# Encoder block with expert retrieval: transpositions instead of products with the identity, first searches read from PSUM, expert numbers without casts, two sums on TensorE

## The diff under test

Four things are changed. The rows of h and of the GLA heads are turned by `transpose` in place of a matmul with the identity. GpSimd's sums are kept for pairs 0 and 3; for pairs 5 and 6 PE multiplies the three tiles of probabilities with ones, and the load of the sub-keys, which stood between the sums, follows them. The first eight of each side are searched in PSUM, and the copy of the scores to SBUF is made ahead of the second eight. The index arithmetic reads the unsigned integers of the searches directly, and the last operation writes the expert numbers as integers.

```diff
-POOL_SUMS = (0, 3, 5, 6)
+POOL_SUMS = (0, 3)
...
             for n, a in enumerate(POOL_SUMS):
-                if n == 2:
-                    pool.wait_ge(s_tile_done, M_AB[2] + 1)
-                    pool.dma_start(late[:, 4096:6144], sub_keys).then_inc(s_late_tables, 16)
                 pool.wait_ge(s_counted, a + 1)
...
+            pool.wait_ge(s_tile_done, M_AB[2] + 1)
+            pool.dma_start(late[:, 4096:6144], sub_keys).then_inc(s_late_tables, 16)
...
                 for t in range(DVT):
-                    last = nc.tensor.matmul(psum[:, bank_of(M_GV[b][0]), 256 + P * t:256 + P * (t + 1)], rows[:, P * t:P * (t + 1)], idn,
-                                            start=True, stop=True)
+                    last = nc.tensor.transpose(psum[:, bank_of(M_GV[b][0]), 256 + P * t:256 + P * (t + 1)], rows[:, P * t:P * (t + 1)], idn)
...
-                    last = nc.tensor.matmul(psum[:, 6 + i, P * f:P * (f + 1)], h_rows[:, c:c + P], idn, start=True, stop=True)
+                    last = nc.tensor.transpose(psum[:, 6 + i, P * f:P * (f + 1)], h_rows[:, c:c + P], idn)
...
-                link(nc.vector.tensor_copy(place_f[:, :, c8], place_2[:, :, c8]))
                 by_place = [P, 2, EIGHT, n]
-                link(nc.vector.tensor_tensor(picked[:, :, c8, 0:n], place_f[:, :, c8].unsqueeze(3).broadcast_to(by_place),
+                link(nc.vector.tensor_tensor(picked[:, :, c8, 0:n], place_2[:, :, c8].unsqueeze(3).broadcast_to(by_place),
                                              count_up[:, 0:n].unsqueeze(1).unsqueeze(1).broadcast_to(by_place), ALU.is_equal))
-                link(nc.vector.tensor_tensor(picked[:, :, c8, 0:n], picked[:, :, c8, 0:n], idx_f[:, :, 0:n].unsqueeze(2).broadcast_to(by_place), ALU.mult))
+                link(nc.vector.tensor_tensor(picked[:, :, c8, 0:n], picked[:, :, c8, 0:n], idx[:, :, 0:n].unsqueeze(2).broadcast_to(by_place), ALU.mult))
                 link(nc.vector.tensor_reduce(sel[:, :, c8], picked[:, :, c8, 0:n], AX.X, ALU.add))
-                link(nc.vector.scalar_tensor_tensor(out=expert_f[:, c8], in0=sel[:, 0, c8], scalar=float(NKEYS), in1=sel[:, 1, c8], op0=ALU.mult, op1=ALU.add))
-                nc.vector.tensor_copy(experts[:, TOPK * b + EIGHT * c:TOPK * b + EIGHT * (c + 1)], expert_f[:, c8]).then_inc(s_experts, 1)
+                nc.vector.scalar_tensor_tensor(out=experts[:, TOPK * b + EIGHT * c:TOPK * b + EIGHT * (c + 1)], in0=sel[:, 0, c8], scalar=float(NKEYS),
+                                               in1=sel[:, 1, c8], op0=ALU.mult, op1=ALU.add).then_inc(s_experts, 1)
...
                 dve.wait_ge(s_key_scores, b + 1)
-                nc.vector.tensor_copy(tk_in.rearrange("p c k -> p (c k)"), psum[:, 5, 256 * (b % 2):256 * (b % 2) + 256]).then_inc(s_key_taken, 1)
-                dve.wait_ge(s_key_taken, b + 1)
+                scored = psum[:, 5, 256 * (b % 2):256 * (b % 2) + 256].rearrange("p (c k) -> p c k", c=2)
+                best_eight([(scored[:, c], tk_cut[:, c], val[:, c], idx[:, c]) for c in range(2)])
                 searches = [(tk_in[:, c], tk_cut[:, c], val[:, c], idx[:, c]) for c in range(2)]
-                best_eight(searches)
-                link.mark(nc.vector.tensor_copy(idx_f[:, :, 0:EIGHT], idx[:, :, 0:EIGHT]))
...
                     inverse(psum[:, 4, BLOCK - 1:BLOCK], D, r2, s_n2_inverse)
+                nc.vector.tensor_copy(tk_in, scored).then_inc(s_key_taken, 1)
+                dve.wait_ge(s_key_taken, b + 1)
                 next_eight(searches)
-                link.mark(nc.vector.tensor_copy(idx_f[:, :, EIGHT:TOPK], idx[:, :, EIGHT:TOPK]))
```

More of the change, by code:

```diff
@@ L328, in layer @@
         tiny = tk(6).rearrange("p (n k) -> p n k", k=TOPK)
-        val, idx, idx_f = tiny[:, 0:2], tiny[:, 2:4].bitcast(U32), tiny[:, 4:6]
-        top, place, place_2, place_f = tiny[:, 6], tiny[:, 8].bitcast(U32), tiny[:, 9:11].bitcast(U32), tiny[:, 11:13]
-        sel, expert_f = tiny[:, 13:15], tiny[:, 15]
+        val, idx = tiny[:, 0:2], tiny[:, 2:4].bitcast(U32)
+        top, place, place_2 = tiny[:, 6], tiny[:, 8].bitcast(U32), tiny[:, 9:11].bitcast(U32)
+        sel = tiny[:, 13:15]
         q_t = tk(7)
```

## What the kernel has to compute

```python
h = x + hybrid_mixer(rms_norm(x, norm1_g), w_in, ..., w_out)   # 4 GLA heads and 16 dilated attention heads
x = h + peer_ffn(rms_norm(h, norm2_g), w_q, sub_keys, peer_u, peer_v)
return rms_norm(x, final_norm_g)

def peer_ffn(h, w_q, sub_keys, expert_u, expert_v):
    q = (x @ w_q).reshape(T, 8, 2, 128)
    s = einsum('thcd,hckd->thck', q, sub_keys)                 # 128 keys on each of two sides
    sc, si = lax.top_k(s, 16)
    cand = (sc[:, :, 0, :, None] + sc[:, :, 1, None, :]).reshape(T, 8, 256)
    top_sc, top_ci = lax.top_k(cand, 16)
    i1 = take_along_axis(si[:, :, 0], top_ci // 16)
    i2 = take_along_axis(si[:, :, 1], top_ci % 16)
    experts = i1 * 128 + i2
    gates = softmax(top_sc)
    a = gelu(einsum('td,thkd->thk', x, expert_u[experts]))
    return einsum('thk,thkd->td', gates * a, expert_v[experts])
```

## Where the time went without the edit

| | us |
|---|---|
| median of three runs | 776.66 |
| the profiled execution, its own time | 776.2 |
| span of its slowest core (the others 768.9 to 772.4) | 774.5 |
| PE busy in the span | 571.3 |
| DVE busy in the span | 359.3 |
| GpSimd (POOL) busy in the span | 195.6 |

### Profiler output for the unedited kernel

One profiled execution on the slowest core, in us unless ns is written; L12 is line 12 of the kernel. 1 busy time (PEld: TensorE's weight loads), 2 busy tenths in 40 slices (PEclk: granted clock), 3 DMA queues, 4 the chain that ended last, 5 costly groups with the idle time before them and its releaser, 6 DMA issues.

```text
span 774.5 us, 6791 instructions; the slowest of 8 cores (768.9 to 774.5 us)
## 1 busy us (share of the span) xinstructions
PE 571.3 (74%) x2654; PEld 306.3 (40%) x2654; DVE 359.3 (46%) x615; ACT 142.3 (18%) x187; POOL 195.6 (25%) x165
## 2 busy tenths in 40 slices
PE   5999999999999999999830545555555555555665
PEld 4876666777787869545310111111111111111111
DVE  3975575343124432455789873343333333333101
ACT  4945463331224211013110100000000000000101
POOL 0110011000000000003438376443444444433000
PEclk9999999999999999999965775656565555556799
DMA  8997656989887679997999999999999999999995
GB/s 257 328 337 246 218 185 205 315 281 284 257 273 215 237 227 335 333 340 245 307 339 335 327 331 339 336 334 335 334 339 335 327 334 330 330 341 338 321 340 205
DMA packets 32722, 231.85 MB, mean 299 GB/s; under 512 B 3681, under 2 KB 3825, under 8 KB 5041
## 3 DMA queue, kind: packets, MB, share of 16 engines
q0 software_dynamic: 19152, 137.37, 53.0%
q1 hardware_dynamic: 13250, 93.61, 37.0%
q10 hardware_dynamic: 288, 0.43, 0.2%
HBM read 230.87 MB, written 0.52 MB: 299 GB/s over the span
## 4 chain that ended last, share of the span: by engine, by line
PE 45%; another core or an unknown queue 17%; DVE 16%; DMA 14%; issue 3%; POOL 2%; ACT 2%; SPq 1%; DVEq 0%; POOLq 0%; ACTq 0%
PE psum L796 7%; DMA ring<-peer_u,vbuf 6%; DMA late<-peer_v,vbuf 5%; PE psum L1161 5%; DVE ring L1611 4%; DVE late L1611 4%; PE psum L736 3%; PE psum L738 3%; PE psum L737 3%; PE psum L818 3%; DMA ring<-x_t 3%; PE psum L807 2%; DVE ring_more L1611 2%; PE psum L768 2%
## 5 line engine op out<-in xcount | busy, mean ns | idle before, releaser
L1161 PE MATMUL psum<-ring,late 128*64 128x512 f32 x328 | 126.2, 916 | 131.3 <-DMA ring<-peer_v,vbuf 89.4
L1161 PEld LDWEIGHTS psum<-ring,late 128*64 128x64 f32 x328 | 27.7, 188 | 230.3 <-DMA ring<-peer_v,vbuf 140.0
L1611 DVE SCALAR_TENSOR_TENSOR late<-late 128x2048 f32<-128x2048 f32 x27 | 61.7, 2291 | 71.0 <-DMA late<-peer_u,vbuf 71.0
L491 POOL DMA_INDIRECT ring<-peer_v,vbuf x41 | 67.3, 1641 | 103.0 <-PE psum L1161 73.7
L1611 DVE SCALAR_TENSOR_TENSOR ring<-ring,late 128x2048 f32<-128x2048 f32 x23 | 52.5, 2290 | 59.1 <-DMA ring<-peer_u,vbuf 59.1
L1182 DVE TENSOR_TENSOR w_parts<-ring,w_parts 128x2048 fp32r<-128x2048 f32 x23 | 52.7, 2292 | 56.1 <-ACT w_parts L503 55.9
L1161 PE MATMUL psum<-ring_more,late 128*64 128x512 f32 x112 | 41.0, 874 | 27.0 <-DMA ring_more<-peer_v,vbuf 27.0
L697 ACT ACTIVATE vbuf<-vbuf 128x16 f32<-128x16 f32 x4 | 0.9, 216 | 299.2 <-DVE late L1611 273.5
L503 ACT CAST w_parts<-ring 128x2048 fp32r<-128x2048 f32 x24 | 45.6, 1899 | 40.5 <-PE psum L753 17.7
L736 PE MATMUL psum<-act,w_parts 128*128 128x512 f32 (+1 forms) x128 | 49.2, 384 | 0.0
L738 PE MATMUL psum<-act,w_parts 128*128 128x512 f32 (+1 forms) x128 | 46.5, 363 | 0.0
(11 more groups left out here) (254 smaller groups left out, 897.7 us busy)
## 6 DMA issues: line engine op xcount, KB each, us to landing
ring<-weights SPq DMA_DIRECT2D x68, 1024.0 KB, 10.6
late<-weights SPq DMA_DIRECT2D x7, 1024.0 KB, 11.8
ring<-x_tok SPq DMA_DIRECT2D x4, 1024.0 KB, 9.9
ring_more<-weights SPq DMA_DIRECT2D x4, 1024.0 KB, 17.0
ring<-x_t SPq DMA_DIRECT2D x3, 1024.0 KB, 19.8
ring<-weights SPq DMA_DIRECT2D x2, 512.0 KB, 9.4
ring<-gate_w SPq DMA_DIRECT2D x1, 1024.0 KB, 27.0
late<-sub_keys POOLq DMA_DIRECT2D x1, 1024.0 KB, 12.6
```

The source lines that it names most:

```text
L491: pool.indirect_dma_start(buffer(n), None, peer_u if what == "u" else peer_v, bass.IndirectOffsetOnAxis(experts[:, r:r + 1], 0)).then_inc( ...
L1161: last = nc.tensor.matmul(psum[OWN * e:OWN * (e + 1), H_BANKS[i]], spread[:, b % 2, k], v_rows[:, BLOCK * c:BLOCK * (c + 1)], start=False, ...
L1611: nc.vector.scalar_tensor_tensor(out=row, in0=row, scalar=1.0, in1=n2, op0=ALU.mult, op1=ALU.mult, accum_out=dots[:, r:r + 1]).then_inc(s_ ...
```

## Measured

Run time stayed within half a per cent, down by 0.26%.

The changed kernel takes 774.10 us (median of 20 runs) beside 776.22 us for the kernel before (median of 21). The ratio is 0.9974, with a 95% interval from 0.9967 to 0.9982: faster by 2.0 us (1.4 to 2.6). The medians are of all runs, while this and every other ratio leaves out the runs in which one die, or both, ran at a lower clock and took over 20 us longer (four of either kernel here).

A forecast was written before the change was run, and what follows sets the result against it. The prediction took the kernel as bound by transfers, with a hole before the expert-row stream. Its terms, 0.95 + 0.8 + 0.4 + 0.2 = 2.35 us, were kept as 2.2, giving 774.5 us, range 773.2 to 776.1.

The forecast's parts named there:

- whatever brings the first gather forward moves the whole stream: Before the expert-row stream: an earlier issue of the first gather moves the whole stream, by up to about 4.15 us.
- The hole of 4.15 us: DMA between 355 and 360 us, just before the expert-row stream: share 0.17, about 4.15 us of transfer time lost.
- Searches on PSUM and two serial casts: Block 0's path on DVE: 0.57 us from the copy, casts about 0.2 each, 0.1 given back; together 0.95 us.
- Turning h: PE before the first query tile: a block takes about 0.14 us transposed instead of 0.26, saving 0.8 us.
- The sums of pairs 5 and 6: Pairs 5 and 6: TensorE no longer idles 0.49 us for GpSimd in pair 6; 0.4 us net for both.
- The heads' turns: PE's four turns of the GLA heads: perhaps 0.4 us saved, half of it counted, 0.2 us.
- the copy of the scores, moved behind the first numbers, costs nothing: DVE after the first expert numbers: gathers are already queued there, so the later copy costs nothing.
- The way to a slower kernel: Costlier PSUM searches and integer arithmetic: first gather 1 us later, end at 777.7 us; slower by over 0.2%: chance 0.04.

## Looking back

### Why the prediction was right, and which term was mis-sized

The main cause of the outcome: the first expert numbers are ready 2.55 us earlier, counted from a fixed instruction ahead of all that is changed, and the first gather (GpSimd's first transfer of expert rows) is issued 2.55 us earlier with them. This gather ends a hole in the transfers between the last weights and the stream of expert rows; from then on the DMA engines are full, at a share of 0.99, for some 360 us. So the stream as a whole moves forward. From the first gather to the end of the core it is 415.3 us before and 415.5 us after (means of the cores, one execution each). The kernel went from 776.22 to 774.10 us, ratio 0.9974 (0.9967 to 0.9982). The prediction said 774.5 us and a gain of 2.2 us by this path. The path is right; that the number came so close is in part luck, as one term was too small by 0.26 us and the time moved by a little less than the first gather did.

- That whatever brings the first gather forward moves the whole stream, up to the size of the hole: shown, as far as the change goes; no run closed the hole. The transfer time lost between 350 and 365 us fell from 4.2 to 2.2 us (mean of the cores), and the time by 2.0. With all of the change in place but the first gather held back by 2.9 us the kernel took 777.96 us, ratio 1.0024 (1.0011 to 1.0038) to the kernel before; held back by 6.4 us it took 780.46 us, 6.4 more than the changed kernel. The shorter searches of the later blocks and the smaller load of GpSimd therefore bring nothing that could be seen. The hole of 4.15 us that the prediction read between 355 and 360 us was that of one core, whose share there was 0.17; on the others it was 0.16 to 0.75, and the mean loss of 4.2 us comes from the longer window.
- Searches on PSUM and two serial casts, predicted 0.95 us: 0.94 measured from the key products to the first gather. Of this the casts give 0.48 us (from the first search to the gather 4.37 before, 3.89 after). The rest, 0.46, is the copy of the scores to SBUF that stood ahead of the first search: its 0.57 us came back but for 0.1, as the first search now starts 0.16 us after the last key product ends, where the copy did after 0.06. The Trainium skill, page "Perfetto Trace Analysis", section "Optimizing Scalar/DVE Operations", gives DVE about 60 ns of access overhead on SBUF and about 125 ns on PSUM. In this trace the search shows no such difference: MAX8 over 128 numbers takes 290 ns from PSUM and 286 ns from SBUF. With the changes on DVE alone the first gather came 0.97 us earlier, and the ratio was 0.9999 (0.9989 to 1.0010) on one chip and 0.9989 (0.9980 to 0.9999) on another; a part of 1 us is at the edge of what such runs resolve. In the trace of the first of the two, all of the kernel ahead of the first gather happened to run 1.0 us late, and the gather stood at 356.2 us, as before.
- Turning h, predicted 0.8 us: 0.73 measured, and the working behind the 0.8 doesn't hold. Its own steps, 0.26 us for a block before and 0.14 after, give 0.96 for eight blocks; 0.8 is not derived. The two figures are also not read alike: 0.26 is 2.05 us divided by eight, while 0.14 comes out of "three in 0.55 us" only if the 0.27 us of the last piece are taken off first, as (0.55 - 0.27) / 2. Read from the starts of the pieces, two pieces of the product with the identity take 0.39 us and three transpositions 0.49, so the pieces of both stand 0.11 us apart, and a block goes from two pieces to one, from 0.22 to 0.11 us. Eight pieces less are 0.9 us. Of these about 0.2 are lost because PE comes to the second half of h before DVE has written it (0.24 us between the weight loads; the second half starts 0.66 us after the first, where four pieces without that wait are about 0.5). So the 0.8 was close because a saving read too small and a wait not foreseen partly cancel. The transposition is 2.0 times as fast. The Trainium skill, page "TensorE: Matmul & The Clock Gate", section "Terms", gives the transposing mode as 4 times faster for FP32; the direction agrees, the measured factor here is 2.0, for blocks of 128 by 128 with their weight loads.
- The sums of pairs 5 and 6, predicted 0.4 us together: 0.43 measured, and not evenly. In pair 6, where PE had waited 0.49 us for GpSimd, the interval is 0.49 us shorter, the added products included. In pair 5 GpSimd's sum had been hidden behind PE's products, and the change costs 0.06 us there.
- The heads' turns, "perhaps 0.4 us, half of which I count": this is the term that was mis-sized. They gave 0.20 and 0.26, together 0.46 us. PE has four pieces less to do at 0.11 us each, and in the 180 us around them it pauses once, for 0.32 us, before the change as after it; so all that it saves there reaches the first gather, and the prediction gives no reason for halving it. With it the sum would have been 2.6 us in place of 2.35; the first gather moved by 2.55. The time moved by 2.0 us (1.4 to 2.6) in one comparison and by 2.2 (1.4 to 3.0) in the other, so whether a few tenths are lost on the way stays open. If they are, they are hardly lost behind the first gather, where the traces have 415.3 us before and 415.5 after, with cores scattering by 1 us.
- That the copy of the scores, moved behind the first numbers, costs nothing: the trace agrees. It starts at 352.74 us, after the numbers (352.39 to 352.56), and GpSimd issues the gathers of the first eight one after another meanwhile.
- The way to a slower kernel, costly searches on PSUM and costly arithmetic on integers, did not come: the search takes 290 ns from PSUM beside 286 ns from SBUF, the comparison on integers 293 ns for 128 elements beside 292 ns on floats.

### What to carry to other kernels

When a kernel ends in a long stretch at full transfer rate, look for the last hole ahead of that stretch and for the one instruction that ends it: here a microsecond on the serial path to that instruction was worth about a microsecond at the end (the gather held back by 6.4 us cost 6.4), and work removed behind it brought nothing that could be seen. What comes once the hole is closed, no run here shows. Measure such small gains as intervals between fixed instructions of the trace, which here agree to 0.1 us on all cores, not by the windows of one core, which lay 1.6 us late in one execution and 1.2 us early in the other. Check the link to the end by holding the instruction back, as a delay can be made as large as the noise asks. Take the price of a piece from the starts of its neighbours, not from the length of a group divided by its count. An engine that hardly pauses on the path passes on all that it saves (0.46 us of four pieces less); a helper engine's sum pays only where its wait is hidden (0.06 us gained in one pair, 0.49 lost in the other).

### What the runs showed of the hardware

- DVE's searches took hardly longer from PSUM than from SBUF (290 and 286 ns for MAX8 over 128 numbers, 290 and 285 ns for FIND_INDEX8), but the first one started 0.1 us later after TensorE's last product than a copy did.
- DVE took unsigned integers and floats mixed in one comparison, and wrote integers from a calculation on floats, at the price of floats alone (293 and 292 ns; for the last step 167 ns with integers written and 168 ns at the median with floats).
- A matmul of FP32 with the identity stands in the trace as two pieces for each block of 128 by 128, a transposition as one; the pieces are 0.11 us apart in both, at a granted clock of 1.00, and a piece alone takes 0.27 us.
- Two chips ran the kernel before at 776.1 and 767.8 us. In the changed kernel the gathers moved 334 GB/s for each core on the first and 339 GB/s on the second, and from the first gather to the end it is 415.5 and 408.8 us. The gain of the change was the same on both within the intervals.
